# Output projection of a hybrid transformer block: rests of later operands and all residual additions go from VectorE to GpSimd

**Trace summary.** How to read it: one execution, slowest core, us unless ns; L and a number is a source line. 1 busy time by engine, 2 the same in 40 slices (tenths; PEclk the granted TensorE clock), 3 DMA queues, 4 the chain that set the end, 5 groups by cost and what they waited for, 6 DMA issues and landing times. The chain is left out here.

```text
span 4452.7 us, 80728 instructions
## 1 busy us (share of the span) xinstructions
PE 3870.9 (87%) x33188; PEld 3116.4 (70%) x33188; DVE 2075.6 (47%) x2860; ACT 1338.9 (30%) x1835; POOL 1050.2 (24%) x834
## 2 busy tenths in 40 slices
PE   6999569678888999999997999569679889999997
PEld 3888445466766888888885888345567677888886
DVE  3464755565547332232235244755556563232234
ACT  5121333233334312211225222333243333222223
POOL 1000510004521322332332000510016313233233
PEclk9999679799998999999998999679789989999998
DMA  4444130100012111111120334130100121111112
GB/s 189 163 156 163 61 117 1 30 27 3 4 61 85 48 38 36 35 33 42 36 74 26 120 125 147 54 114 1 30 28 4 36 90 57 47 47 47 47 47 94
DMA packets 72136, 285.77 MB, mean 64 GB/s; under 512 B 8000, under 2 KB 11328, under 8 KB 66880
## 3 DMA queue, kind: packets, MB, share of 16 engines
q1 hardware_dynamic: 55744, 201.53, 13.1%
q10 hardware_dynamic: 16128, 80.49, 5.0%
HBM read 226.67 MB, written 47.45 MB: 62 GB/s over the span
## 5 line engine op out<-in xcount | busy, mean ns | idle before, releaser
L3297 DVE SCALAR_TENSOR_TENSOR y<-ps,taps,y 128x1023 f32<-128x1023 f32 (+1 forms) x132 | 134.2, 1016 | 865.1 <-DVEq L3295 857.9
L497 PE MATMUL ps<-h_hi,wu_hi 128*128 128x512 f32 x1680 | 460.0, 371 | 9.6 <-PEq L3197 9.6
L497 PE MATMUL ps<-h_hi,wu_raw_rest 128*128 128x512 f32 x1680 | 459.5, 371 | 0.0
L497 PE MATMUL ps<-h_whole_rest,wu_hi 128*128 128x512 f32 x1680 | 459.0, 371 | 0.0
L3389 POOL TENSOR_TENSOR wu_raw_rest<-wu_raw,wu_hi 128x1024 fp32r<-128x1024 f32 x84 | 201.3, 2396 | 1031.3 <-POOLq L3388 1031.3
L497 PE MATMUL ps<-h_hi,w_hi 128*128 128x512 f32 (+1 forms) x1200 | 313.8, 366 | 35.2 <-PEq L493 35.2
L497 PEld LDWEIGHTS ps<-h_hi,wu_hi 128*128 128x128 f32 x1680 | 294.5, 188 | 66.0 <-issue 9.9
L497 PEld LDWEIGHTS ps<-h_hi,wu_raw_rest 128*128 128x128 f32 x1680 | 294.8, 188 | 56.3
L497 PEld LDWEIGHTS ps<-h_whole_rest,wu_hi 128*128 128x128 f32 x1680 | 294.2, 188 | 56.2
L497 PE MATMUL ps<-h_whole_rest,w_hi 128*128 128x512 f32 (+1 forms) x1200 | 311.9, 364 | 0.0
L497 PE MATMUL ps<-h_hi,w_raw_rest 128*128 128x512 f32 (+1 forms) x1200 | 311.8, 364 | 0.0
(11 more groups left out here) (411 smaller groups left out, 7694.4 us busy)
## 6 DMA issues: line engine op xcount, KB each, us to landing
wu_raw<-in_w_up_dram SPq DMA_DIRECT2D x88, 512.0 KB, 3.2
w_raw<-in_w_in_dram SPq DMA_DIRECT2D x54, 512.0 KB, 4.7
ada_w<-in_ada_rest_dram ACTq DMA_DIRECT2D x27, 1024.0 KB, 6.1
rows<-rows ACTq DMA_DIRECT2D x42, 640.0 KB, 4.7
wd_raw<-in_w_down_dram SPq DMA_DIRECT2D x40, 512.0 KB, 4.1
h_whole<-rows SPq DMA_DIRECT2D x24, 640.0 KB, 6.7
ada_w<-in_ada_rest_dram ACTq DMA_DIRECT2D x27, 512.0 KB, 4.9
wd_raw<-in_w_out_dram SPq DMA_DIRECT2D x16, 512.0 KB, 3.3
```

What stands on the lines that cost most here:

```text
L497: mm = pe.matmul(ps[:, lo:lo + width], w[a][:, t, :], rhs[b][:, t, lo:lo + width], start=(t == 0 and i == 0), stop=(t == n_k - 1 and i == 2))
L3297: dve.scalar_tensor_tensor(y[:, s, lo + 1:hi], ps[s][:, lo:hi - 1], k.taps[:, s, 0:1], y[:, s, lo + 1:hi], ALU.mult, ALU.add).then_inc(own ...
```

**Timings so far.**

| what | before |
|---|---|
| time, median of 3 runs (lowest to highest) | 4455.67 us (4452.32 to 4456.72) |
| span of the profiled execution | 4452.7 us |
| TensorE matmuls busy | 3870.9 us (87%) |
| VectorE busy | 2075.6 us (47%) |
| ScalarE busy | 1338.9 us (30%) |
| GpSimd busy | 1050.2 us (24%) |
| first layer's projection, last segment (1378 to 1440 us): PE, VectorE, GpSimd busy; granted clock | 41.50, 52.18, 8.66 of 62 us; 0.80 |
| second layer's, last segment and tail (3662 to 3700 us) | 29.35, 32.05, 0.00 of 38 us; 0.79 |

**Task.**

```python
o_l = jnp.concatenate([a_l, b_l, c_l, d_l], axis=-1) @ w_out
...
x_l = x_l + mod_l[2] * rms_norm(o_l, norm_post_mix[layer])
f_l = conv_ffn(modulate(rms_norm(x_l, norm_pre_ffn[layer]), mod_l[3], mod_l[4]),
               ffn_w_up[layer], ffn_conv_w[layer], ffn_conv_b[layer], ffn_w_down[layer])
```

**Modification.** Three kinds of work go from VectorE (`dve`) to GpSimd (`pool`): the weight rests of loads 4 to 15, the rests of the projection's input for segments 1 and 2, and the addition of the scaled output to the residual (`add_x`). GpSimd rounded those weights (`weights`) already; it now works instance by instance, and `first_up(1)`, the split of a weight for the up projection, comes after all of these. TensorE waits on new semaphores accordingly.

```diff
-    def add_x(self, dve, s, p):
+    def add_x(self, pool, s, p):
...
-        dve.wait_ge(scaled.sem, scaled.at(8 * s + p + 1))
-        dve.tensor_tensor(x, x, self.y(s, t), ALU.add).then_inc(x_added.sem, 1)
+        pool.wait_ge(scaled.sem, scaled.at(8 * s + p + 1))
+        pool.tensor_tensor(x, x, self.y(s, t), ALU.add).then_inc(x_added.sem, 1)
...
-                    pe.wait_ge(w_lo_done.sem, w_lo_done.at(load_of[i] + 1))
+                    if load_of[i] < early:
+                        pe.wait_ge(w_lo_done.sem, w_lo_done.at(load_of[i] + 1))
+                    else:
+                        pe.wait_ge(w_lo_pool.sem, w_lo_pool.at(load_of[i] - early + 1))
...
-                    if i + 3 in fresh:
+                    if fresh.get(i + 3, early) < early:
                         rest_w(fresh[i + 3])
...
-                            for u in group:
-                                ref.add_x(dve, s - 1, u)
...
-                    if s < last:
-                        rest_o(s + 1, p)
...
-                    if 1 <= u <= KD:
-                        ref.add_x(dve, last, u - 1)
...
-                for j in (0, *range(4, len(loads))):
-                    weights(j)
+                def rest_w(j):
+                    q = loads[j][0] % 4
+                    pool.wait_ge(w_hi_done.sem, w_hi_done.at(j + 1))
+                    pool.tensor_tensor(w_lo[q], w_raw[q], w_hi[q].bitcast(F32), ALU.subtract).then_inc(w_lo_pool.sem, 1)
+
+                def rest_o(s, t):
+                    pool.wait_ge(o_hi_done.sem, o_hi_done.at(8 * s + t + 1))
+                    pool.tensor_tensor(k.o_lo[:, t, cols(s)], k.oT[:, t, cols(s)], k.hi[:, t, cols(s)].bitcast(F32),
+                                       ALU.subtract).then_inc(o_lo_pool.sem, 1)
+
+                weights(0)
+                for i, (s, p, t) in enumerate(instances):
+                    j = fresh.get(i + 3, 0)
+                    if j >= early:
+                        weights(j)
+                        rest_w(j)
                     if j == 7:
                         first_up(0)
+                    if s and 2 <= p <= 5:
+                        for u in (2 * p - 4, 2 * p - 3):
+                            ref.add_x(pool, s - 1, u)
+                    if s < last:
+                        rest_o(s + 1, p)
                 first_up(1)
+                for u in tiles:
+                    ref.add_x(pool, last, u)
```

More of the change, by code:

```diff
@@ L3102, in mix_out_ffn_phase @@
             k.mark(m) for m in "w_hi_done w_lo_done o_hi_done o_lo_done out_done evicted spilled".split())
+        w_lo_pool, o_lo_pool = k.mark("w_lo_pool"), k.mark("o_lo_pool")
+        early = 4
         ref = Refresh(k, segs, orders, 2, 3, 4, mixed,
@@ L3468, in halves @@
                     def halves(u):
-                        pe.wait_ge(o_lo_done.sem, o_lo_done.at(8 * s + u + 1))
+                        if s:
+                            pe.wait_ge(o_lo_pool.sem, o_lo_pool.at(8 * (s - 1) + u + 1))
+                        else:
+                            pe.wait_ge(o_lo_done.sem, o_lo_done.at(u + 1))
                     segment_products(pe, place_of(i), (w_hi[t % 4], w_lo[t % 4]), (k.hi, k.o_lo), cols(s), KD,
@@ L3719, in mix_out_ffn_phase @@
                 m.base += count
-        for m, count in ((w_hi_done, len(loads)), (w_lo_done, len(loads)), (o_hi_done, end), (o_lo_done, end),
+        for m, count in ((w_hi_done, len(loads)), (w_lo_done, early), (w_lo_pool, len(loads) - early),
+                         (o_hi_done, end), (o_lo_done, KD), (o_lo_pool, end - KD),
                          (out_done, end), (evicted, end), (spilled, 16 * (last + 1))):
```

**Predicted.** VectorE was taken to bound the output projection from the second segment on. Moved rests and additions cost 20 and 18 us in the two layers, 38 in all, less a quarter 29, giving 4485 us, range 4463 to 4506.

**After the run.** New time over old: 1.0062, so slower.

| | before | after |
|---|---|---|
| time, median (lowest to highest), 4 runs each | 4455.86 us (4452.32 to 4456.72) | 4481.21 us (4476.29 to 4486.17) |
| ratio to before, 95% interval | | 1.0062 (1.0050 to 1.0074) |
| span of the profiled execution | 4452.7 us | 4483.9 us |
| first layer: first matmul of the output projection to the first of the loop over up-projection tiles | 181.77 us | 193.28 us |
| second layer: the same stretch | 158.95 us | 171.33 us |

The kernel became 25.4 us slower, 0.62%. The two stages with the change grew by 11.51 and 12.38 us, 23.9 us together. The profiled execution is 31.2 us longer than that of before; the other 7.3 us lie where the program is unchanged. Such stretches differ from run to run: over the six profiled executions of this study the first output projection began at 1270.5 to 1281.6 us.

The account below looks back on a forecast made before the run.

Parts of the forecast that it names:

- VectorE, not TensorE, bounds the second and third segments: Output projection from the second segment on: TensorE sat idle 9.81 us in the first layer until VectorE added the last squares.
- Moved work still holds VectorE up: On SBUF data GpSimd and VectorE seem to take turns, so a moved operation holds VectorE up for GpSimd's longer time.
- The prices: Per moved operation: weight rest 1.22 to 2.41 us; 512-column addition 0.65 to about 1.2; half of either for 256 columns.
- The sum: Second and third segments: 20 us first layer, 18 second, 38 in all; less a quarter for VectorE's gaps, 29 us.
- The tail left out: Tail of the projection: its eight additions were not counted, since TensorE has the first up projection to do meanwhile.
- The way to the other side: Second and third segments: GpSimd runs freely, VectorE loses about 20 us per layer, about 4436 us; chance of faster 0.07.

**Why the prediction was right.**

It said 4485 us, slower, with 4463 to 4506 as the range; the kernel took 4481.21.

The main cause of the outcome: an operation of GpSimd that reads SBUF, and an operation of VectorE on two SBUF operands, take turns. Work moved from VectorE to GpSimd therefore still holds VectorE up wherever both are at work, and for longer, because GpSimd needs about twice the time. VectorE handed over 104 operations that had taken it 70.9 us, and its busy time fell by only 6.7 us. In the third segments of the two layers, where TensorE waits for VectorE, the kernel lost 18.3 us, and VectorE was busy 15.6 us longer there. The turns were shown directly by 14 subtractions added to the old kernel on GpSimd, with nothing waiting for them: the kernel became 24.8 us slower (ratio 1.0056, 1.0039 to 1.0073), and pairs of VectorE operations of 1.3 to 1.5 us took 4.67. With writes of zeros in place of the subtractions, GpSimd as busy, it took what the old kernel takes (0.9996, 0.9987 to 1.0006).

The Trainium skill, page "SBUF — State Buffer", section "SBUF: two separate sides", states this as a port pair that the two engines share by an exclusive lock, held for a whole instruction; a VectorE operation with two SBUF inputs collides only with a GpSimd operation that reads SBUF. The subtractions (4.67 us for a pair) and the writes of zeros (1.41) agree with it. The Trainium skill, page "Perfetto Trace Analysis", section "Optimizing Scalar/DVE Operations", also warns that moving work between these two engines might not help; here it cost 25.4 us.

Point by point:

- VectorE, not TensorE, bounds the second and third segments. It held for the third ones: TensorE's idle time for the last sum of squares in the first layer went from 9.81 to 16.47 us when VectorE became slower. It did not hold for the first layer's second segment, which took 44.4 us before and after with TensorE busy all through it.
- Moved work still holds VectorE up. It held, as above. The prediction read it from one collision in the trace of before, a GpSimd subtraction of 3.46 us beside a VectorE pair of 3.52 instead of 1.41. The same trace has a second one, in the second layer: a pair of scalings of 256 columns that took 3.84 us instead of 0.87.
- The prices. A weight rest was put at 2.41 us on GpSimd and took 2.50 on average. An addition of 512 columns was put at 1.2 us, half of that; two of the 24 took 1.28, the others 1.70 to 1.74, and a narrow one took 0.85 to 1.2 instead of 0.6. The step mis-sized is the scaling of a lone subtraction's time: most additions meet VectorE's operations and are held up themselves.
- The sum. 38 us, less a quarter for work that falls into gaps, gave 29. The two stages grew by 23.9 us in the profile and the kernel by 25.4. That the total came so near is partly luck, since its parts missed both ways. By its own prices, before the quarter is taken off, the sum has about 11 us for the first layer's second segment, which cost nothing, and about 9 for that layer's third, which cost 12.2. In the second layer it has about 11 and 7; the two segments cost 7.0 and 6.1. Both parts of the change cost: the additions alone 12.5 us (ratio 1.0029), the rests alone 10.9 (1.0022).
- The tail left out. It held: GpSimd's eight additions made VectorE's work from the first scaling to the last sum 9.9 us instead of 8.5 in the first layer, and TensorE, busy with the up projection, waited 0.46 us for that sum and 2.9 instead of 1.9 us for the rests after it.
- The way to the other side, GpSimd running freely and 4436 us. It didn't come: VectorE's operations on two SBUF operands were stretched where GpSimd subtracted or added at the same time.

The rival looked at afterwards was order: each addition waits in GpSimd's queue, and the chain of scaling, addition, square and sum gets longer. Alone it would have put nearly the whole loss on the additions and none on the rests, and left unawaited subtractions free; all three came out otherwise. But order has a share that the runs don't separate. In the second layer's second segment, 7.0 us of the growth, VectorE's busy time rose by 2.3 us only, and TensorE waited 9.5 instead of 4.0 us for weight rests. GpSimd now came to that segment's last weight behind input rests and additions, 28.6 us after the segment's first matmul instead of 15.9; with the rests alone moved it was 26.5 us, and the wait 7.4. A share of the additions' cost may be the longer chain.

**What to carry to other kernels.**

Before work goes from VectorE to GpSimd, look in the trace for a spot where both are busy on SBUF: if the same VectorE operation takes far longer there and ends only after GpSimd's, moved work can cost VectorE up to GpSimd's time. Here 154.6 us of work on GpSimd gave 64 of the 70.9 us back to VectorE. It cost nothing in the first layer's second segment, where TensorE was busy throughout (44.4 us before and after); that such a move can gain time was not shown. Look also at what the moved work will stand behind in GpSimd's program. An idle share of GpSimd (24% busy before) is no sign of room.

**What the runs showed that had not been expected.**

With 14 subtractions of GpSimd added to the kernel before, VectorE advanced by one operation per GpSimd operation, of 256 or 512 columns alike, where GpSimd had one subtraction after another to do. There a rest of 256 columns went from 0.42 to 2.11 us and a scaling of 512 from 0.70 to 2.34, while GpSimd did one subtraction every 2.33 us. Under such pressure the number of VectorE's operations, for these sizes, sets its speed more than their length. GpSimd pays by VectorE's length: its subtractions took 2.22 us where they took turns with an operation of 512 columns and 1.95 with one of 256 (the first of either batch aside).

And not all of VectorE's work is held up. Timeline of VectorE, then of GpSimd, in the changed kernel's up projection, where VectorE reads one operand from PSUM (`ps`) and one from SBUF:

```profile
1470.93 1.28 DVE L3304 SCALAR_TENSOR_TENSOR y<-ps,taps,y 128x1023 f32<-128x1023 f32 x1
1472.36 0.48 DVE L3299 SCALAR_TENSOR_TENSOR y<-ps,taps,y 128x255 f32<-128x255 f32 x1
1472.99 0.48 DVE L3304 SCALAR_TENSOR_TENSOR y<-ps,taps,y 128x255 f32<-128x255 f32 x1
```

```profile
1472.10 2.34 POOL L3391 TENSOR_TENSOR wu_raw_rest<-wu_raw,wu_hi 128x1024 fp32r<-128x1024 f32 x1 [25.76 <-POOLq L3390]
```

The two operations of 255 columns that lie wholly inside GpSimd's 2.34 us subtraction take 0.48 us each. In the kernel before, 132 operations stand at the first of these two lines, and 63 of them ran beside a TENSOR_TENSOR operation of GpSimd. Beside one or not, those of 1,023 columns took 1.282 to 1.285 us and those of 255 took 0.482 to 0.485.
